# Modulation products of the Q, K, V stage: fp32 on four 32-column strips instead of split float32r weights

**Profiler page.** One profiled execution on the slowest core, in us unless ns is written; L12 is line 12 of the kernel. 1 busy time (PEld: TensorE's weight loads), 2 busy tenths in 40 slices (PEclk: granted clock), 3 DMA queues, 4 the chain that ended last, 5 costly groups with the idle time before them and its releaser, 6 DMA issues.

```text
span 1749.5 us, 31721 instructions
## 1 busy us (share of the span) xinstructions
PE 1693.0 (97%) x11702; PEld 1639.5 (94%) x11702; DVE 1047.3 (60%) x2018; ACT 661.1 (38%) x1277; POOL 162.8 (9%) x181
## 2 busy tenths in 40 slices
PE   7999999999999999999999968999999899999996
PEld 3799999999999999999999958999999899999996
DVE  3733433556546554433325489888888867767778
ACT  5443333233332333222223235666666622232223
POOL 0000000000000000000000020000000034444452
PEclk9999999999999999999999988999999999999999
DMA  9446454223312332121123412666666866666642
GB/s 320 122 134 193 145 157 119 77 68 91 100 51 67 102 91 60 47 62 39 45 75 95 139 49 74 234 233 233 236 244 241 329 234 241 227 244 240 241 173 112
DMA packets 209637, 261.72 MB, mean 150 GB/s; under 512 B 18699, under 2 KB 162999, under 8 KB 209574
## 3 DMA queue, kind: packets, MB, share of 16 engines
q1 hardware_dynamic: 202854, 252.22, 43.5%
q10 hardware_dynamic: 6720, 8.67, 1.4%
HBM read 181.95 MB, written 78.90 MB: 149 GB/s over the span
## 4 chain that ended last, share of the span: by engine, by line
PE 88%; DVE 7%; DMA 2%; issue 1%; ACT 1%; SPq 1%; DVEq 0%; ACTq 0%
PE PS L1286 45%; PE PS L1505 34%; PE PS L1214 2%; PE PS L1339 1%; PE PS L1230 1%; DVE RG L1576 1%; DMA araw<-in_w_ada 1%; DVE XX L1576 1%; PE PS L1422 1%; PE PS L1414 1%; PE PS L1416 1%; DMA RG<-xm_d 1%; DVE WHL L2057 1%; DMA raw<-in_w_in 1%; PE PS L1278 0%
## 5 line engine op out<-in xcount | busy, mean ns | idle before, releaser
L1505 PE MATMUL PS<-XX,WHL 128*128 128x264 f32 x5376 | 671.8, 287 | 25.1 <-DVE XX L1576 10.6
L1505 PEld LDWEIGHTS PS<-XX,WHL 128*128 128x128 f32 x5376 | 666.1, 190 | 30.9 <-DVE XX L1576 12.3
L1286 PE MATMUL PS<-XH,whi 128*128 128x352 f32 x1728 | 563.2, 326 | 1.8 <-issue 1.8
L1286 PE MATMUL PS<-XH,wlo 128*128 128x352 f32 x1728 | 555.2, 321 | 0.0
L1286 PE MATMUL PS<-XL,whi 128*128 128x352 f32 x1728 | 554.9, 321 | 0.0
L1286 PEld LDWEIGHTS PS<-XH,whi 128*128 128x128 f32 x1728 | 324.8, 188 | 4.1 <-issue 1.9
L1286 PEld LDWEIGHTS PS<-XL,whi 128*128 128x128 f32 x1728 | 325.3, 188 | 1.1
L1286 PEld LDWEIGHTS PS<-XH,wlo 128*128 128x128 f32 x1728 | 325.0, 188 | 0.0
L699 POOL TENSOR_TENSOR WS_<-WR 128x256 f32<-128x256 f32 (+1 forms) x32 | 24.7, 771 | 1356.8 <-DMA WR<-in_w_up 1001.2
L1581 DVE TENSOR_TENSOR wlo<-raw,whi 128x1024 fp32r<-128x1024 f32 x72 | 88.0, 1222 | 104.9 <-ACT whi L805 104.0
L805 ACT ACTIVATE whi<-raw 128x1024 fp32r<-128x1024 f32 x72 | 75.9, 1054 | 92.7 <-PE PS L1286 89.0
(11 more groups left out here) (342 smaller groups left out, 1750.8 us busy)
## 6 DMA issues: line engine op xcount, KB each, us to landing
xd_d<-RG SPq DMA_DIRECT2D x105, 528.0 KB, 2.7
XX<-xd_d SPq DMA_DIRECT2D x105, 528.0 KB, 6.2
raw<-in_w_in SPq DMA_DIRECT2D x64, 512.0 KB, 5.1
araw<-in_w_ada SPq DMA_DIRECT2D x48, 512.0 KB, 5.5
WR<-in_w_up SPq DMA_DIRECT2D x16, 1024.0 KB, 6.1
WR<-in_w_down SPq DMA_DIRECT2D x32, 512.0 KB, 3.5
zp_d<-zr ACTq DMA_DIRECT2D x16, 512.0 KB, 2.7
Z<-zp_d SPq DMA_DIRECT2D x8, 1024.0 KB, 5.8
```

What stands on the lines that cost most here:

```text
L1286: ins = pe.matmul(PB[:, bank, 0:BLK], w[:, w0:w0 + P], x[:, k, a0:a1], start=(k == 0 and j == 0), stop=(k == n_k - 1 and j == 2))
L1505: ins = pe.matmul(acc(ACC[i])[:, u, :], w[wx], x[xx], start=(i < 4 and k == 0 and j == 0), stop=(k == n_k - 1 and j == 2), skip_group_chec ...
```

**Old kernel.**

| | before |
|---|---|
| profiled execution | 1751.41 us (span 1749.5 us) |
| TensorE busy | 1693.0 us (97%) |
| VectorE busy / ScalarE busy | 1047.3 us (60%) / 661.1 us (38%) |
| stretch 80 to 270 us, TensorE / VectorE / ScalarE busy | 187.75 / 70.81 / 67.78 us |
| granted TensorE clock there, of full speed | 1.00 |
| wait of TensorE for VectorE's `AROW` (L1214), once | 2.2 us |
| L811, 32 copies to `ahi`, median | 1.059 us |
| L1586, 32 subtractions to `alo`, median | 1.224 us |

**Reference program.**

```python
def _layer(x, c, ...):
    mod = (jax.nn.silu(c) @ w_ada + b_ada)[:, None, :]
    sh1, sc1, gt1, sh2, sc2, gt2 = jnp.split(mod, 6, axis=-1)
    h = _rmsnorm(x, g1n) * (1 + sc1) + sh1
    mix, ... = _mixer(h, ...)          # h @ w_in gives q, k, v, gates and more
    x = x + gt1 * mix
    h = _rmsnorm(x, g2n) * (1 + sc2) + sh2
    x = x + gt2 * (jnp.square(jax.nn.relu(h @ w_up)) @ w_down)
```

**Change tried.** The group now multiplies the unsplit fp32 tile of w_ada by the fp32 conditioning vectors, nine columns and 23 of zeros. The eight k-tiles go to four sets of 32 output partitions in turn, so that the four matmuls of a group write different partitions of one bank, and two groups add up. VectorE sums the four sets by one `tensor_reduce` after the transposes. The buffers `ahi`, `alo` and `cS` and the work that filled them go. A tile of w_ada stays in its buffer until TensorE has used it, and SyncE asks for the tile of w_in ahead of the two of w_ada.

```diff
-    cS = sb("cS", [P, KT, P], F32R, scope=early)
-    cT = sb("cT", [P, KT, NB], scope=early)
+    cT = sb("cT", [P, KT, 32], scope=early)
...
         def atile(a, slot, q, c0):
             if not (isinstance(a, int) and a < 2):
-                sp.wait_ge(s["alo_done"], a - 1)
+                sp.wait_ge(s["a_used"], a - 1)
...
                 t = T1_ + 4 * h + k
+                if isinstance(h, int) and h == H - 1 and k >= 2:
+                    tile(t + 2, k % 2, w_in[:, :, [XC, CG][k - 2]:][:, :, 0:P])
+                else:
+                    tile(t + 2, k % 2, w_in[:, :, bass.ds(cols[k], P)])
                 for x in range(2):
                     a = 2 * k + x + 2
                     if isinstance(h, int) and h == H - 1 and a >= 8:
                         continue
                     atile(8 * h + a, x, a % 4, 2048 + 1024 * h + 512 * (a // 4))
-                if isinstance(h, int) and h == H - 1 and k >= 2:
-                    tile(t + 2, k % 2, w_in[:, :, [XC, CG][k - 2]:][:, :, 0:P])
-                else:
-                    tile(t + 2, k % 2, w_in[:, :, bass.ds(cols[k], P)])
...
-        def ahi_(a, slot):
-            act.wait_ge(araw_in[slot], 8 * (a - slot) + 16)
-            if not (isinstance(a, int) and a < 2):
-                act.wait_ge(s["a_used"], a - 1)
-            act.activation(ahi[:, slot, :], araw[:, slot, :], ACT.Copy).then_inc(s["ahi_done"], 1)
...
                         for x in range(2):
                             a = 2 * k + x
-                            pe.wait_ge(s["alo_done"], 8 * h + a + 1)
+                            pe.wait_ge(araw_in[x], 8 * (8 * h + 2 * k) + 16)
...
                             for y in range(2):
-                                for w in (ahi, alo):
-                                    ins = pe.matmul(M[:, 4, :], cS[:, 2 * (a % 4) + y, :], w[:, x, 512 * y:512 * y + 512],
-                                                    start=(a % 4 == 0 and y == 0 and w is ahi), stop=(a % 4 == 3 and y == 1 and w is alo))
+                                kt = 2 * (a % 4) + y
+                                r = 32 * (kt % 4)
+                                ins = pe.matmul(M[r:r + 32, 4, :], cT[:, kt, :], araw[:, x, 512 * y:512 * y + 512],
+                                                start=kt < 4, stop=kt >= 4)
                             ins.then_inc(s["a_used"], 1)
...
-        def alo_(a, slot):
-            dve.wait_ge(s["ahi_done"], a + 1)
-            dve.tensor_tensor(alo[:, slot, :], araw[:, slot, :], ahi[:, slot, :].bitcast(F32), ALU.subtract) \
-               .then_inc(s["alo_done"], 1)
...
-                    link(dve.tensor_tensor(dst, ps[:, :, 0:NB],
-                                           PC[:, bass.ds(BAR + 4 * q, 4)].rearrange("p (x o) -> p x o", o=1).to_broadcast([P, 4, NB]),
-                                           ALU.add))
-                    dve.tensor_tensor(dst, ps[:, :, 32:32 + NB], dst, ALU.add).then_inc(s["mod_done"], 1)
+                    link(dve.tensor_reduce(dst, M[:, 3, :].rearrange("p (x s c) -> p x c s", s=4, c=32)[:, :, 0:NB, :],
+                                           mybir.AxisListType.X, ALU.add))
+                    dve.tensor_tensor(dst, dst, PC[:, bass.ds(BAR + 4 * q, 4)].rearrange("p (x o) -> p x o", o=1)
+                                      .to_broadcast([P, 4, NB]), ALU.add).then_inc(s["mod_done"], 1)
```

More of the change, by code:

```diff
@@ L155, in layer_kernel @@
     araw = sb("araw", [P, 2, 1024], scope=gates)
-    ahi = sb("ahi", [P, 2, 1024], F32R, scope=gates)
-    alo = sb("alo", [P, 2, 1024], F32R, scope=gates)
     zr = sb("zr", [P, 2, T], scope=gates)
@@ L235, in layer_kernel @@
     xt_free pool_done csig_done ct_done ct_used gw_done sm_done h_hi h_lo hf_done
-    araw_in0 araw_in1 ahi_done alo_done a_used z_out0 z_out1 gate_mm gate_sum gate_act gate_rows r_out cols_mm cols_done
+    araw_in0 araw_in1 a_used z_out0 z_out1 gate_mm gate_sum gate_act gate_rows r_out cols_mm cols_done
     m_out z_in zu_in rb_in cu_in cu_out qk_done kt_done vt_done upre_done num_done unum_done cup_done ucup0_done
@@ L822, in _ @@
         hi(1, 1)
-        ahi_(0, 0)
-        ahi_(1, 1)
         def phase1(h):
-            last = isinstance(h, int) and h == H - 1
             for k in range(4):
@@ L832, in phase1 @@
                     act.wait_ge(z_out[slot], 64 * h + 32 * (k // 2))
-                a_after = 2 if isinstance(h, int) and h == k == 0 else 0
                 for b, (a0, a1) in enumerate(BLOCKS):
@@ L844, in phase1 @@
                                        ACT.Copy).then_inc(acc_free[b], 1)
-                    if b == a_after and not (last and k == 3):
-                        for x in range(2):
-                            ahi_(8 * h + 2 * k + 2 + x, x)
                 hi(t + 2, slot)
@@ L1229, in ada0 @@
                 for x in range(2):
-                    ins = pe.matmul(M[0:NB, 3 + q % 2, :], cT[:, n % 4 * 2 + x, :],
+                    ins = pe.matmul(M[0:NB, 3 + q % 2, :], cT[:, n % 4 * 2 + x, 0:NB],
                                     araw0[:, n % RING0, 512 * x:512 * x + 512], start=(n % 4 + x == 0), stop=(n % 4 == 3 and x == 1))
@@ L1582, in lo @@
                .then_inc(s["lo_done"], 1)
-        def alo_(a, slot):
-            dve.wait_ge(s["ahi_done"], a + 1)
-            dve.tensor_tensor(alo[:, slot, :], araw[:, slot, :], ahi[:, slot, :].bitcast(F32), ALU.subtract) \
-               .then_inc(s["alo_done"], 1)
         dve.memset(epsc[:], EPS)
         dve.memset(bg15[:], 0.0).then_inc(s["sm_done"], 1)
-        dve.memset(cS[:].bitcast(F32), 0.0)
+        link(dve.memset(cT[:], 0.0))
         dve.memset(GW[:].bitcast(F32), 0.0)
@@ L1596, in _ @@
         ct = M[:, 2, 128:128 + NB * KT].rearrange("p (k c) -> p k c", c=NB)
[L1597 to L1600, removed]
+        dve.tensor_copy(cT[:, :, 0:NB], ct).then_inc(s["ct_used"], 1)
         def arow0(q):
@@ L1692, in _ @@
         lo(1, 1)
-        alo_(0, 0)
-        alo_(1, 1)
         def phase1(h):
-            last = isinstance(h, int) and h == H - 1
             for k in range(4):
-                if not (last and k == 3):
-                    for x in range(2):
-                        alo_(8 * h + 2 * k + 2 + x, x)
                 q = 4 + 2 * h + k // 2
@@ L1708, in phase1 @@
                     dve.wait_ge(s["rowt_done"], q + 1)
-                    ps = M[:, 3, :].rearrange("p (x c) -> p x c", c=P)
                     dst = MOD[:, bass.ds(4 * q, 4), :]
-                    link(dve.tensor_tensor(dst, ps[:, :, 0:NB],
-                                           PC[:, bass.ds(BAR + 4 * q, 4)].rearrange("p (x o) -> p x o", o=1).to_broadcast([P, 4, NB]),
-                                           ALU.add))
-                    dve.tensor_tensor(dst, ps[:, :, 32:32 + NB], dst, ALU.add).then_inc(s["mod_done"], 1)
+                    link(dve.tensor_reduce(dst, M[:, 3, :].rearrange("p (x s c) -> p x c s", s=4, c=32)[:, :, 0:NB, :],
+                                           mybir.AxisListType.X, ALU.add))
+                    dve.tensor_tensor(dst, dst, PC[:, bass.ds(BAR + 4 * q, 4)].rearrange("p (x o) -> p x o", o=1)
+                                      .to_broadcast([P, 4, NB]), ALU.add).then_inc(s["mod_done"], 1)
                 else:
```

**Forecast.** TensorE was taken to bound the Q, K, V stage: +5.4 us for 16 groups, less 2.2 us of AROW wait, plus about 1 us of new wait, sum +4 us; forecast 1759 us, range 1735 to 1770.

**After the run.** Run time went down by 0.72%.

The kernel takes 1739.43 us after the change, the median of 5 runs (1737.66 to 1740.76), against 1753.33 us before (5 runs, 1749.22 to 1757.12): a ratio of 0.9928, 95% interval 0.9911 to 0.9945. It is faster, by 0.7%: the ratio gives about 12.6 us (9.6 to 15.6 us by that interval), the two medians stand 13.9 us apart. The profiled execution took 1740.76 us.

A forecast was written before the change was run, and what follows sets the result against it.

The forecast's parts named there:

- That every modulation group is on the path of TensorE, which bounds the stage: Q, K, V stage: 16 modulation groups of 1.86 us, 29.8 us, all on TensorE's path with nothing between.
- What a pass costs: Modulation groups: an fp32 matmul of 512 columns is two passes of about 0.44 us each, as in the startup stage.
- How strips overlap: Modulation groups: matmuls start in order, five steps of 0.44 us, 2.2 us a group; 0.34 us more, times 16, +5.4 us.
- the strongest way to the other side: Modulation groups: four strips fully side by side, kernel about 1738 us; no own chance, faster by over 0.2% had 0.36.
- What a group saves if all strips run side by side: Modulation groups: a group would cost 0.88 us, the Q, K, V stage 15.7 us less.
- That the split work was off the path: Q, K, V stage: 32 copies on ScalarE and 32 subtractions on VectorE are off the path, except at the start.
- The two waits at the start of the stage: Q, K, V stage start: the 2.2 us AROW wait goes; a new wait of about 1 us for second weight tiles comes.

**Why the prediction was wrong.**

The prediction was 1759 us, some 4 us slower than before; the kernel became faster, by about 12.6 us.

The main cause, shown: the four fp32 matmuls of a modulation group run side by side in the four 32-column strips, all strips from the first moment on. Each such matmul shows as two passes in the trace; a group of eight passes takes 0.99 us on four strips, 1.84 us on two and 3.55 us on one, where the split float32r form took 1.86 us; the kernel times are 1739.4, 1752 to 1753 and 1779.1 us, against 1753.3 us before (1750.0 us in the runs beside those with one and two strips). The fp32 form on one strip is a loss of some 26 to 29 us; on two it gains nothing; four turn it into a gain of about 13.

- **That every modulation group is on the path of TensorE, which bounds the stage: right.** TensorE was busy for 187.75 of the 190 us from 80 to 270 us before the change. With one strip the kernel grew by 40 us over four strips, 16 times the 2.5 us by which a group grew.
- **What a pass costs: right.** An fp32 matmul of 512 columns was read from the startup stage as two passes of 0.44 us. With one strip eight passes took 3.55 us, 0.44 us each.
- **How strips overlap: wrong, and this is the step that failed.** The prediction let a strip start only when the matmul ahead of it in the program had begun its second pass: five steps of 0.44 us, 2.2 us a group, 0.34 us more than before, 5.4 us more for the 16 groups. In the trace four passes start together and four more 0.44 us later: two steps. With two strips used in the order 0, 0, 1, 1 the second strip also started at once, behind two whole matmuls of the first, and the group took 1.84 us, as with the order 0, 1, 0, 1. A strip that is still at work holds up only its own matmuls, at least for the four matmuls of a group. The prediction had no row on this and chose a picture of the queue; the other picture, all strips side by side, it named as the strongest way to the other side, with 1738 us.
  The Trainium skill, page "TensorE: Matmul & The Clock Gate", section "Why this matters for your kernels", says that small outputs placed at different sets of 32 PSUM partitions land in different column groups, and gives 2.38 times for three tiles. The runs agree and go further: four strips took 0.99 us for what one strip did in 3.55 us, 3.6 times.
- **What a group saves if all strips run side by side: too large in the prediction, for a reason that was missed.** It had 0.88 us for such a group, 0.98 us less than before, 15.7 us for 16. The trace has 0.65 to 0.68 us less, up to 10.9 us in all: 0.99 us for the group, and 0.2 us more to get into the strips and back to the full array. The weights of the next product are loaded only when the strips have ended; TensorE's weight loads stand for 0.84 us there, where they are otherwise hidden under the matmul ahead. That 1738 us lies so near the measured 1739.4 us is in part luck: the estimate took some 5 us too much off for the groups, and took it off 1754.73 us, where the profiled execution of before had 1751.41 us.
  The Trainium skill, page "TensorEngine Tiling (Array Packing)", section "Tiling Modes", says that a change of tiling mode drains the engine. The late weight load fits that, though no run separates a drain from other causes; the price here is the 0.2 us.
- **That the split work was off the path: right.** With the 32 copies and 32 subtractions put back, on data that no transfer has to bring, the kernel took 1739.1 us, as without them (1739.4 us).
- **The two waits at the start of the stage: right in kind.** TensorE's wait of 2.2 us for `AROW`, VectorE's copy of the modulation rows, went, and a wait for the second pair of weight tiles came, 1.4 us instead of the 1 us predicted, with a group in two halves of 1.05 us besides, some 2.5 us together. The prediction took the median of 4.7 us for the transfer; this one stands in the chain with 5.98 us. The prediction had 1.2 us to gain here; the two about cancel.

**What to carry to other kernels.**

A product with few output rows in fp32 can beat the split float32r form if its k-tiles are spread over the four 32-column strips; here two strips were not enough. Count the passes of the fullest strip, not those of the program, and add the way into the strips and back: a group of two steps of 0.44 us cost about 1.2 us in all (1.86 less 0.68 us). Before settling on a picture of how a queue starts work, look whether any row shows it; where none does, the pictures are rivals, the range has to hold both, and the sign of the change stays open. And when removed work is put back for a test, see that it does not hang on a transfer that the change has moved: the same 64 instructions cost nothing that the runs can tell on resident data, and 30 us on tiles that were asked for later.

**What the runs showed of the hardware that was not expected.**

- Passes of different strips start together even when several passes of one strip stand between them in the program: with two strips in the order 0, 0, 1, 1, two passes were running from the start and the group took four steps of 0.43 us.
- Behind waits of 2.4 to 3.8 us TensorE ran at its lower clock, seven times in the stage: with the split on the raw tiles the 36 matmuls behind each wait took 6.6 to 7.3 us in the chain, where the kernel without those waits needs 5.9 us, and behind the wait that ended at 118.03 us matmuls stood 0.29 us apart in place of 0.16 us, the level of 1.2 GHz; the mean granted clock was 0.94 from 82 to 268 us, where it was 1.00 without them.
